# Reordering the first weight group of each feed-forward's second matrix, and moving VectorE's weight split at a norm

## The chip, the cores and the metric

The kernel runs on one core of one Trainium2 chip. Its time is the device time in microseconds (us) of one launch; lower is better. The kernel before was run three times.

## The reference

Sequence 256, model width 1024, everything in float32. The program is a two-layer block followed by one layer of another kind. Cut to what matters here:

```
D_MODEL, SEQ, D_FF, DEPTH = 1024, 256, 2816, 2

def swiglu(x, w_in, w_out):                 # w_in: 1024 x 5632, w_out: 2816 x 1024
    gate, up = split(x @ w_in, 2)
    return (silu(gate) * up) @ w_out

for i in range(DEPTH):
    h = h + 0.5 * swiglu(rms_norm(h, g_ffn1[i]), ffn1_w_in[i], ffn1_w_out[i])
    h = h + mixer_i(rms_norm(h, g_mix[i]))               # i = 0: MLA attention, i = 1: "fox" attention
    h = h + 0.5 * swiglu(rms_norm(h, g_ffn2[i]), ffn2_w_in[i], ffn2_w_out[i])
    gate = sigmoid(rms_norm(h, g_ple[i]) @ ple_w_gate[i])
    h = h + gate * (p[i] @ ple_w_proj[i])
return second_block(h)        # one norm, one wide projection, attention, gates, an output projection
```

So there are four feed-forwards (named f0 to f3 in the kernel), two gated embeddings (p0, p1), nine norms whose result feeds a matrix (n0 to n8), the two mixers and the second block (b2).

## The kernel before

**Stages.** They follow each other in the order n0 f0, n1 mla, n2 f1, n3 p0, n4 f2, n5 fox, n6 f3, n7 p1, n8 b2. The 256 rows are two tiles of 128 (`t` = 0 and 1; "tile 1" and "tile 2" below are t = 0 and t = 1).

**Weights.** Every weight matrix is streamed in groups of 128 x 2048 float32 (1 MB) through a ring of four slots. SyncE fetches a group into `raw`; ScalarE rounds it into `wh` (L943, "high half"); VectorE subtracts to get the remainder `wl` (L1341, the "split"); TensorE then uses both. All groups have one running number `g`, and each engine takes them in that order. SyncE may fetch group g once VectorE has split group g - 4; ScalarE may round group g once TensorE is through with group g - 4. VectorE's place for each split is written out by hand in its own program: `split_to(n)` issues the splits of all groups below n that are not issued yet. Each product is three matmuls: high x high, high x remainder, remainder x high.

**Activations.** `xh` and `xl` are the high half and the remainder of the normalised rows, transposed. For a norm, TensorE transposes eight 128 x 128 blocks of a tile (L544), ScalarE makes the eight `xh` (L979) and VectorE the eight `xl` (`rest`, L1367), each engine going two blocks ahead of the other at most.

**Accumulators.** A fill `q` has one bank for each tile; even and odd fills use the two halves. Before TensorE writes fill q it waits until fill q - 2 has been read: `open_tile(q, t)` waits for the reader of one tile only.

**A feed-forward.** Eleven chunks of the first matrix, each a fill of 256 gate and 256 up columns; ScalarE's silu (L1001) and then VectorE's product `gated` (L1452) read it, and TensorE transposes the result. Then the second matrix: eleven groups, each adding two k blocks of 128 to fills q and q + 1 (columns 0 to 511 and 512 to 1023). Fill q takes the accumulator of chunk 9, fill q + 1 that of chunk 10, which is the last one before it. In `wide_tile` (L515, L516, L519) both fills of a tile are written in turn.

**The order around a norm.** `next_norm` is VectorE's program from the end of a feed-forward: residual of tile 1 (L1432), its eight `xl`, residual of tile 2, `split_to(done[0] + more)`, the eight `xl` of tile 2. `more` is 0 at n1, 2 at n3 and n7, 1 at n5. The two groups ahead are split before the norm. `ple` ends in the same way for n4 and n8, with one split between `embed(1)` and the `xl` of tile 2.

**Who uses the groups next.** At n4, n5 and n8 TensorE runs `first_fill`: all of tile 1 on two groups, with tile 2's transposes ahead of its seventh k block, and then all of tile 2 on the same two groups; the third group comes after both. At n3 and n7 it runs its `ple`: the projection on the first group, tile 2's transposes, and then `wide_stage(g + 1, ...)`, which goes over groups g + 1 to g + 4 for tile 1 and then over the same four for tile 2. There the groups split with `more` = 2 are g + 2 and g + 3.

Of the kernel before, what the change touches and what calls it, by code (L numbers as in the profile page):

```python
# [26 lines left out]
P = 128  # L27
S = 256
NT = S // P
D = 1024  # L30
# [92 lines left out]
def build(nc, I, out):  # L123
    with ExitStack() as ctx:
# [341 lines left out]
        def _(pe):  # L466
# [7 lines left out]
            def open_tile(q, t):  # L474

                if q >= 2:
                    pe.wait_ge(acc_read[q % 2], acc_reads(q - 2) - 1 + t)
# [24 lines left out]
            def wide_tile(g, q, t, ah_, al_, k0, first, last, between=None, x_wait=None):  # L502

                s = g % RING
                for k in range(2):
                    if x_wait:
                        x_wait(t, k0 + k)
                    if between and k == 1:
                        between()
                    xa = ah_[:, k0 + k, t * P:(t + 1) * P]  # L510
                    xb = al_[:, k0 + k, t * P:(t + 1) * P]
                    st, en = first and k == 0, last and k == 1
                    for n in range(2):
                        r = slice(k * D + n * 512, k * D + (n + 1) * 512)
                        pe.matmul(acc(q + n, t), xa, wh[:, s, r], start=st, stop=False)  # L515
                        pe.matmul(acc(q + n, t), xa, wl[:, s, r], start=False, stop=False)  # L516
                    for n in range(2):
                        r = slice(k * D + n * 512, k * D + (n + 1) * 512)
                        mm = pe.matmul(acc(q + n, t), xb, wh[:, s, r], start=False, stop=en)  # L519
                        if en and t == 0:  # L520
                            mm.then_inc(acc_ready, 1)
                if t == NT - 1:
                    mm.then_inc(w_used, 1)

            def wide_stage(g0, q, ah_, al_, kts, k_first=0, x_wait=None, between=None, tiled=False):


                if not tiled:
                    open_acc(q)
                    open_acc(q + 1)  # L530
                last = kts // 2 - 1
                for t in range(NT):
                    if tiled:
                        open_tile(q, t)
                        open_tile(q + 1, t)
                    for j in range(last + 1):
                        if t == 0:
                            wait_group(g0 + j)
                        wide_tile(g0 + j, q, t, ah_, al_, k_first + 2 * j, j == 0, j == last,
                                  between if t and j == last else None, x_wait)  # L540
# [16 lines left out]
            def turn_h(name, r):  # L557

                def work():
                    rows_ready(pe, r, 0)  # L560
                    turn_rows(name, 0)
                return work
# [26 lines left out]
            def ffn(name, nname, r, after, r_after, with_p=None):  # L589

                g0, q0, f0, r0 = PLAN[name]

                def chunk(c, i=0):

                    q, g = q0 + c, g0 + 2 * c
                    open_acc(q, i)
                    for k in range(2):
                        wait_group(g + k, i)
                        tall_group(g + k, q, xh, xl, 4 * k, 4, 512, k == 0, k == 1)
                        if k == 0:  # L600
                            turn_products(c - 1, i)

                def turn_products(c, i=0):

                    b, q = c % 2, q0 + c
                    pe.wait_ge(acc_read[q % 2], acc_reads(q) + 2 * i)
                    if r0[b] + c // 2 > 0:
                        pe.wait_ge(m_read[b], r0[b] + c // 2 + i)
                    for t in range(NT):
                        for k in range(2):  # L610
                            mm = turn(b, slice(k * S + t * P, k * S + (t + 1) * P),
                                      a_n[:, b, t, k * P:(k + 1) * P])
                    mm.then_inc(m_ready[b], 1)

                peel = 3 if g0 == 0 else 1
                first_fill(nname, r, g0, q0)
                for c in range(1, peel):
                    chunk(c)
                with pe.Fori(0, (FCH - peel) // 2) as i:
                    for c in range(2):  # L620
                        chunk(peel + c, i)
                q, g = q0 + FCH, g0 + 2 * FCH
                for c in range(FCH):
                    wait_group(g + c)
                    pe.wait_ge(m_read[c % 2], r0[c % 2] + c // 2 + 1)
                    for t in range(NT):
                        if c == 0:
                            open_tile(q, t)
                            open_tile(q + 1, t)
                        wide_tile(g + c, q, t, ah, al, 2 * c, c == 0, c == FCH - 1,  # L630
                                  turn_h(after, r_after) if t and c == FCH - 1 else None)
                    if c == 0:
                        turn_products(FCH - 1)
                        if with_p is not None:
                            open_m(2, r0[2])
                            pe.wait_ge(p_in, 16 * (with_p + 1))
                            for t in range(NT):
                                for k in range(2):
                                    mm = turn(2, slice(k * S + t * P, k * S + (t + 1) * P),
                                              p_n[:, t, k * P:(k + 1) * P])  # L640
                            mm.then_inc(m_ready[2], 1)
                    if g0 == 0 and c in TABLE_AT:

                        j = TABLE_AT.index(c)
                        pe.wait_ge(const_ready, 1)
                        open_m(3, r0[3] + j)
                        pe.matmul(M[0:H8, 3, :], rb[:, H8 * j:H8 * j + H8], onehot[:, 512 * j:512 * j + 512],
                                  start=True, stop=True).then_inc(m_ready[3], 1)
# [678 lines left out]
        def _(dve):  # L1327
# [26 lines left out]
            def split_to(n):  # L1354
                for g in range(done[0], min(n, NGROUPS)):
                    split(g)
                done[0] = max(done[0], min(n, NGROUPS))

            def rest(name, r, t):

                for k in range(DK):
                    b = 2 * t + k % 2
                    if r + t == 0 and k == 4:
                        split_to(1)
                    dve.wait_ge(xh_done, NT * DK * r + DK * t + k + 1)
                    c = NORM_GAIN[r] + k
                    dve.scalar_tensor_tensor(xl[:, k, t * P:(t + 1) * P], M[:, b, (k // 2) * P:(k // 2 + 1) * P],  # L1367
                                             gains[:, c:c + 1], xh[:, k, t * P:(t + 1) * P].bitcast(F32),
                                             ALU.mult, ALU.subtract).then_inc(m_read[b], 1)
# [65 lines left out]
            def next_norm(name, r, q, g, scale, more=1):  # L1435

                for t in range(NT):
                    residual(q, g, scale, t)
                    if t:
                        split_to(done[0] + more)  # L1440
                    rest(name, r, t)

            def ffn(name, r, after):

# [223 lines left out]
            def ple(name, nname, r, after):  # L1668

                g, q, _, _ = PLAN[name]  # L1670

                def embed(t):
                    for n in range(2):
                        fill = q + 2 + n
                        dve.wait_ge(acc_read[fill % 2], acc_reads(fill) - 1 + t)
                        dve.wait_ge(acc_read[(q + n) % 2], acc_reads(q + n))
                        cols = slice(512 * n, 512 * n + 512)
                        link(dve.tensor_tensor(gate[:, t, cols], gate[:, t, cols], pp[:, t, cols], ALU.mult))
                        e = dve.tensor_tensor(h[:, t, cols], h[:, t, cols], gate[:, t, cols], ALU.add)
                        if n:  # L1680
                            e.then_inc(h_added, 1)

                split_to(g + 5)
                embed(0)
                split_to(g + 7)
                rest(after, r + 1, 0)
                embed(1)
                split_to(done[0] + 1)
                rest(after, r + 1, 1)

            ple("p0", "n3", 3, "n4")
            ffn("f2", 4, "n5")
# [386 lines left out]
```

## Time and profile before

| | us |
|---|---|
| three runs | 1450.80, 1453.61, 1461.57 |
| median | 1453.61 |
| span of the profiled execution | 1454.7 |
| TensorE busy in it | 1399.9 |
| VectorE busy | 814.5 |
| ScalarE busy | 684.7 |

The profiled execution has no time of its own beside the three; its span, first to last instruction, is 1.1 us above the median. Matmuls overlap in the records (about 0.39 us each, one started every 0.23 us), so distances between starts say more than durations.

### The profile page before, as it was taken

To read this page: it belongs to the slowest core of one execution; us is meant where nothing else is said; L and a number is where in the kernel's file an instruction comes from. 1 tells how busy PE (TensorE), PEld (TensorE's weight loads), DVE (VectorE), ACT (ScalarE), POOL (GpSimd) and SP (SyncE) were. 2 spreads that over 40 slices of the span, in tenths; PEclk is the share of its full clock that TensorE was granted. 3 is DMA by queue.
4 is the path that set the end of the run, shared out by engine and by line. 5 is a ranking of instruction groups with operands and counts; after the bars stand their busy time and mean duration, and the time that the engine had idled before them with its cause. 6 is when DMAs were issued, how large, how long until landed. Compare 5 with 4: busy or idle time off the path is not lost.

```text
span 1454.7 us, 18227 instructions
## 1 busy us (share of the span) xinstructions
PE 1399.9 (96%) x6732; PEld 1145.2 (79%) x6732; DVE 814.5 (56%) x1137; ACT 684.7 (47%) x955; POOL 116.1 (8%) x166
## 2 busy tenths in 40 slices
PE   6999998899999999999999999999999999999897
PEld 4888777788888887888888787888887877777675
DVE  4755448675555556555445584555546455545553
ACT  5444336645444447444435454544436443354532
POOL 2000004500000001000003200000001100000500
PEclk9999999899999999999999999999999999999999
DMA  8665535123665644665644512565644744433430
GB/s 256 205 190 177 187 132 175 59 95 114 191 186 178 226 153 141 198 190 185 209 140 146 202 59 95 180 193 179 217 156 159 265 146 144 146 111 95 160 116 29
DMA packets 146530, 232.14 MB, mean 160 GB/s; under 512 B 8776, under 2 KB 102120, under 8 KB 146209
## 3 DMA queue, kind: packets, MB, share of 16 engines
q1 hardware_dynamic: 143584, 222.52, 46.4%
q0 software_dynamic: 2560, 8.58, 2.2%
q8 instruction: 42, 0.69, 0.2%
q10 hardware_dynamic: 320, 0.16, 0.1%
q14 instruction: 24, 0.19, 0.0%
HBM read 230.13 MB, written 1.10 MB: 159 GB/s over the span
## 4 chain that ended last, share of the span: by engine, by line
PE 87%; DVE 6%; ACT 3%; POOL 2%; issue 1%; DMA 1%; SPq 0%; POOLq 0%; DVEq 0%; ACTq 0%
PE acc L485 16%; PE acc L487 16%; PE acc L486 16%; PE acc L515 9%; PE acc L516 9%; PE acc L519 9%; PE misc L544 5%; PE misc L711 2%; PE misc L680 2%; DVE wl L1341 1%; ACT wh L943 1%; PE misc L664 1%; ACT xh L979 1%; DVE xl L1367 1%; PE acc L688 1%
## 5 line engine op out<-in xcount | busy, mean ns | idle before, releaser
L1341 DVE TENSOR_TENSOR wl<-raw,wh 128x2048 fp32r<-128x2048 f32 (+1 forms) x208 | 470.8, 2269 | 283.3 <-ACT wh L943 282.9
L943 ACT ACTIVATE wh<-raw 128x2048 fp32r<-128x2048 f32 (+1 forms) x208 | 391.2, 1888 | 162.9 <-PE acc L519 155.5
L485 PE MATMUL acc<-wh,xh 128*128 128x512 f32 (+2 forms) x1104 | 437.7, 396 | 14.5 <-DVE wl L1341 10.1
L487 PE MATMUL acc<-wh,xl 128*128 128x512 f32 (+2 forms) x1104 | 429.2, 389 | 0.0
L486 PE MATMUL acc<-wl,xh 128*128 128x512 f32 (+2 forms) x1104 | 428.5, 388 | 0.0
L485 PEld LDWEIGHTS acc<-wh,xh 128*128 128x128 f32 x1104 | 209.4, 190 | 58.9 <-DVE wl L1341 9.9
L487 PEld LDWEIGHTS acc<-wh,xl 128*128 128x128 f32 x1104 | 208.9, 189 | 43.4
L486 PEld LDWEIGHTS acc<-wl,xh 128*128 128x128 f32 x1104 | 209.7, 190 | 40.6 <-issue 0.4
L515 PE MATMUL acc<-wh,ah 128*128 128x512 f32 x352 | 139.5, 396 | 2.0 <-DVE a_n L1452 2.0
L516 PE MATMUL acc<-wl,ah 128*128 128x512 f32 x352 | 137.8, 392 | 0.0
L519 PE MATMUL acc<-wh,al 128*128 128x512 f32 x352 | 108.9, 391 | 0.0
L1007 ACT ACTIVATE ah<-misc 128x512 f32 (+1 forms) x44 | 26.3, 598 | 161.2 <-PE misc L544 161.2
L1001 ACT ACTIVATE sg<-acc,rstd 128x256 f32<-128x256 f32 x88 | 41.4, 475 | 100.7 <-PE acc L487 100.6
L1908 POOL TENSOR_SCALAR rstd<-ssq 128x1 f32<-128x1 f32 x20 | 8.7, 435 | 955.6 <-ACT hn L963 955.4
L515 PEld LDWEIGHTS acc<-wh,ah 128*128 128x128 f32 x352 | 66.1, 188 | 20.0 <-issue 6.1
L1459 DVE TENSOR_TENSOR al<-misc,ah 128x512 f32 (+1 forms) x44 | 30.4, 691 | 88.2 <-ACT ah L1007 88.2
L979 ACT ACTIVATE xh<-misc,gains 128x128 fp32r<-128x128 f32 x144 | 45.2, 365 | 71.8 <-PE misc L544 54.5
L519 PEld LDWEIGHTS acc<-wh,al 128*128 128x128 f32 x352 | 66.1, 188 | 14.9
L516 PEld LDWEIGHTS acc<-wl,ah 128*128 128x128 f32 x352 | 66.2, 188 | 13.5
L515 PE MATMUL acc<-wh,xh 128*128 128x512 f32 x160 | 63.9, 399 | 2.0 <-DVE xl L1884 1.4
L516 PE MATMUL acc<-wl,xh 128*128 128x512 f32 x160 | 62.8, 392 | 0.0
L1367 DVE SCALAR_TENSOR_TENSOR xl<-misc,gains,xh 128x128 fp32r<-128x128 f32 x144 | 43.9, 346 | 33.2 <-ACT xh L979 33.2
(269 smaller groups left out, 1423.2 us busy)
## 6 DMA issues: line engine op xcount, KB each, us to landing
raw<-in_ffn_w_in_dram SPq DMA_DIRECT2D x176, 512.0 KB, 4.7
raw<-in_ffn_w_out_dram SPq DMA_DIRECT2D x88, 512.0 KB, 4.4
raw<-in_w_in_dram SPq DMA_DIRECT2D x64, 512.0 KB, 4.7
raw<-in_fox_w_in_dram SPq DMA_DIRECT2D x24, 512.0 KB, 4.2
raw<-in_ple_w_gate_dram SPq DMA_DIRECT2D x16, 512.0 KB, 4.0
win<-bias_by_offset POOLq DMA_DIRECT2D x24, 192.0 KB, 3.3
raw<-in_mla_w_o_dram SPq DMA_DIRECT2D x8, 512.0 KB, 4.0
raw<-in_fox_w_o_dram SPq DMA_DIRECT2D x8, 512.0 KB, 4.4
```

The source lines that it names most:

```text
L485: pe.matmul(dst, hi, rhs_h, start=first, stop=False)
L486: pe.matmul(dst, hi, rhs_l, start=False, stop=False)
L487: return pe.matmul(dst, lo, rhs_h, start=False, stop=last)
L515: pe.matmul(acc(q + n, t), xa, wh[:, s, r], start=st, stop=False)
L516: pe.matmul(acc(q + n, t), xa, wl[:, s, r], start=False, stop=False)
L519: mm = pe.matmul(acc(q + n, t), xb, wh[:, s, r], start=False, stop=en)
L544: return pe.transpose(M[0:rows, b, cols], src, m[:, :])
L943: act.activation(wh[:, s, 0:n], raw[:, s, 0:n], ACT.Copy).then_inc(hi_done, 1)
L979: act.activation(xh[:, k, t * P:(t + 1) * P], M[:, b, (k // 2) * P:(k // 2 + 1) * P], ACT.Copy, scale=gains[:, c:c + 1]).then_inc(xh_done, 1)
L1001: act.activation(sg[:, c % 2, t, :], acc(q, t)[:, 0:256], ACT.Silu, scale=rstd[:, t:t + 1]).then_inc(silu_done, 1)
L1341: dve.tensor_tensor(wl[:, s, 0:n], raw[:, s, 0:n], wh[:, s, 0:n].bitcast(F32), ALU.subtract)\
L1367: dve.scalar_tensor_tensor(xl[:, k, t * P:(t + 1) * P], M[:, b, (k // 2) * P:(k // 2 + 1) * P], gains[:, c:c + 1], xh[:, k, t * P:(t + 1) ...
```

## The change

In each feed-forward, the first group of the second matrix is no longer done by `wide_tile`. A new function writes all of it that goes to fill q, for both tiles, and then all that goes to fill q + 1, and opens each accumulator tile just ahead of its first matmul. The count of matmuls stays the same (24). On VectorE, the split in `next_norm` and the one at the end of `ple` move from ahead of tile 2's eight `xl` to behind them. ScalarE, SyncE and GpSimd keep their programs.

```
+            def wide_first(g, q, ah_, al_):
+                s = g % RING
+                for n in range(2):
+                    for t in range(NT):
+                        open_tile(q + n, t)
+                        for k in range(2):
+                            r = slice(k * D + n * 512, k * D + (n + 1) * 512)
+                            cols = slice(t * P, (t + 1) * P)
+                            mm = products(acc(q + n, t), ah_[:, k, cols], al_[:, k, cols], wh[:, s, r], wl[:, s, r],
+                                          k == 0, False)
+                mm.then_inc(w_used, 1)
...
                 for c in range(FCH):
                     wait_group(g + c)
                     pe.wait_ge(m_read[c % 2], r0[c % 2] + c // 2 + 1)
-                    for t in range(NT):
-                        if c == 0:
-                            open_tile(q, t)
-                            open_tile(q + 1, t)
-                        wide_tile(g + c, q, t, ah, al, 2 * c, c == 0, c == FCH - 1,
-                                  turn_h(after, r_after) if t and c == FCH - 1 else None)
+                    if c == 0:
+                        wide_first(g, q, ah, al)
+                    else:
+                        for t in range(NT):
+                            wide_tile(g + c, q, t, ah, al, 2 * c, False, c == FCH - 1,
+                                      turn_h(after, r_after) if t and c == FCH - 1 else None)
...
                 for t in range(NT):
                     residual(q, g, scale, t)
-                    if t:
-                        split_to(done[0] + more)
                     rest(name, r, t)
+                split_to(done[0] + more)
...
                 split_to(g + 7)
                 rest(after, r + 1, 0)
                 embed(1)
+                rest(after, r + 1, 1)
                 split_to(done[0] + 1)
-                rest(after, r + 1, 1)
```

## Rows read from the trace of the kernel before

**Rows 1.** The page, busy time of the engines.

```profile
PE 1399.9 (96%) x6732; PEld 1145.2 (79%) x6732; DVE 814.5 (56%) x1137; ACT 684.7 (47%) x955; POOL 116.1 (8%) x166
```

**Rows 2.** Waits of TensorE: waiting line and releaser, us in total, times, longest.

```profile
PE acc L485 <- DVE wl L1341: 10.1, 3, 7.4
PE acc L485 <- DVE xl L1367: 3.2, 4, 0.8
PE acc L515 <- DVE a_n L1452: 2.0, 4, 0.5
```

**Rows 3.** Timeline, first to second matrix of f0: start, us, engine, operation.

```profile
143.87 0.39 PE L486 MATMUL acc<-wl,xh 128*128 128x512 f32 x1
144.10 0.39 PE L487 MATMUL acc<-wh,xl 128*128 128x512 f32 x1
144.99 0.47 PE L515 MATMUL acc<-wh,ah 128*128 128x512 f32 x1 [0.50 <-DVE a_n L1452]
145.03 0.48 DVE L1452 SCALAR_TENSOR_TENSOR a_n<-acc,rstd,sg 128x256 f32<-128x256 f32 x1 [0.20 <-ACT sg L1001]
...
150.58 0.60 PE L544 MATMUL misc<-ident,a_n 128*128 128x128 f32 x4
```

**Rows 4.** The page, weight loads of the second matrices' first product.

```profile
L515 PEld LDWEIGHTS acc<-wh,ah 128*128 128x128 f32 x352 | 66.1, 188 | 20.0 <-issue 6.1
```

**Rows 5.** Timeline, norm n4 ahead of f2.

```profile
569.84 2.29 DVE L1341 TENSOR_TENSOR wl<-raw,wh 128x2048 fp32r<-128x2048 f32 x1 [0.67 <-ACT wh L943]
570.24 0.63 ACT L979 ACTIVATE xh<-misc,gains 128x128 fp32r<-128x128 f32 x2 [0.43 <-PE misc L544]
571.31 0.40 PE L487 MATMUL acc<-wh,xl 128*128 128x512 f32 x1
572.05 0.60 DVE L1367 SCALAR_TENSOR_TENSOR xl<-misc,gains,xh 128x128 fp32r<-128x128 f32 x2
...
572.54 0.47 PE L485 MATMUL acc<-wh,xh 128*128 128x512 f32 x1 [0.83 <-DVE xl L1367]
...
575.36 0.39 PE L485 MATMUL acc<-wh,xh 128*128 128x512 f32 x1
```

**Rows 6.** Timelines of VectorE, ScalarE and TensorE, norm n3 ahead of p0.

```profile
537.72 2.29 DVE L1341 TENSOR_TENSOR wl<-raw,wh 128x2048 fp32r<-128x2048 f32 x1 [0.26 <-ACT wh L943]
540.50 2.29 DVE L1341 TENSOR_TENSOR wl<-raw,wh 128x2048 fp32r<-128x2048 f32 x1 [0.49 <-ACT wh L943]
542.71 0.60 DVE L1367 SCALAR_TENSOR_TENSOR xl<-misc,gains,xh 128x128 fp32r<-128x128 f32 x2
...
545.07 0.61 DVE L1367 SCALAR_TENSOR_TENSOR xl<-misc,gains,xh 128x128 fp32r<-128x128 f32 x2 [0.18 <-ACT xh L979]
...
541.61 0.63 ACT L979 ACTIVATE xh<-misc,gains 128x128 fp32r<-128x128 f32 x2
...
545.19 1.91 ACT L943 ACTIVATE wh<-raw 128x2048 fp32r<-128x2048 f32 x1
...
544.06 0.39 PE L515 MATMUL acc<-wh,xh 128*128 128x512 f32 x1
```

**Rows 7.** Timeline of VectorE, norm n5 ahead of fox.

```profile
757.49 0.28 DVE L1341 TENSOR_TENSOR wl<-raw,wh 128x128 fp32r<-128x128 f32 x1
```

**Rows 8.** Timeline of TensorE, the longest idle stretch after the start.

```profile
1382.62 3.78 PE L859 MATMUL acc<-flip,orev 128*128 128x128 f32 x16 [3.99 <-POOL orev L2011]
```

**Rows 9.** Windows: stretch, its length, busy time of each engine, granted TensorE clock, DMA share, GB/s.

```profile
1381.20:1387.80 6.60, 5.18 (x20) 4.90 (x21) 0.73 (x2) 1.36 (x3) 1.36 (x1) 0.50 0.00 1
264.00:268.30 4.30, 1.41 (x10) 0.84 (x9) 1.43 (x3) 1.27 (x3) 4.05 (x7) 1.00 0.56 175
268.50:282.00 13.50, 12.87 (x49) 10.21 (x50) 6.97 (x20) 9.76 (x22) 10.88 (x19) 0.50 0.05 19
1350.50:1353.70 3.20, 3.20 (x5) 1.30 (x4) 2.07 (x4) 1.41 (x3) 0.00 (x0) 0.50 0.00 0
1422.00:1430.00 8.00, 6.35 (x32) 5.03 (x32) 7.93 (x10) 3.00 (x3) 0.00 (x0) 1.00 0.00 0
```

## The prediction, made before the changed kernel was run

> **What bounds the kernel now.** I began with the busy times: TensorE is busy for 1399.9 of 1454.7 us, VectorE for 814.5 [rows 1]. So 55 us are open to any reordering, and only a wait on TensorE's side is worth anything. The list of what TensorE waited for comes next [rows 2]. Two of its entries are this change's targets: four waits of L515 for `a_n`, 0.5 us each, and four waits of L485 for `xl`, up to 0.8 us. The entry above them is a warning: when a weight split is late, TensorE stands still for as long as it takes. (The 10.1 us there are three waits in other places, 7.4 of them at the very start.) Then I read the timelines at the five kinds of place that the diff touches, asking each time which wait ends last, and what VectorE does around it. I measure stalls from matmul start to matmul start, where 0.227 us is the ordinary step (144.10 less 143.87 [rows 3]).
>
> **Part 1, the first group of the second matrix (4 places).** At f0 the last matmul of chunk 10 starts at 144.10 and the first of the second matrix at 144.99, because both accumulators of a tile must be open and the second is still being read by `gated` [rows 3]. The 24 matmuls end where the transposes start, at 150.58. From 144.10 to there is 6.48 us; 25 steps of 0.227 are 5.67. After the change fill q is open already (chunk 9 was read long before), so all 25 steps run at the ordinary pace: 0.80 us gained. The readers of chunk 10 need not hurry: TensorE now asks for fill q + 1 after twelve matmuls, at 144.33 + 2.7 = 147.0, and the second tile's `gated` ends at 145.51 [rows 3]. The split of this group and the `al` of chunk 0 come before `gated` in VectorE's queue, so they are not late either. The other three feed-forwards show the same step of 0.88 us to the first matmul. Sum: 4 x 0.80 = 3.2 us gained. If something else held the first matmul, this would be 0; a loss has no mechanism, since the matmuls, their number and the later waits stay.
>
> One rule speaks against the new order. The Trainium skill ("TensorE: Matmul & The Clock Gate", section "Step-by-step: what each phase is for") says that loading is decoupled from computing so that weights are loaded once and used for several matmuls. `wide_tile` uses one stationary block for four matmuls in a row and the next for two; the new function changes the block more often. By that rule each place would need 8 more loads, at 0.188 us [rows 4] some 1.5 us if nothing hid them. The trace does not agree that there is a saving to lose: 6732 loads stand beside 6732 matmuls [rows 1], so every matmul brings its own load already, and `first_fill`, which has the new order, steps at 0.227 us.
>
> **Part 2, one split moved at n4 and n8 (2 places).** At n4 VectorE starts the split at 569.84, just before ScalarE has the first `xh` of tile 2 (570.24), so the first `xl` of tile 2 is held up until the split is over, and TensorE, done with tile 1 at 571.31, starts tile 2 only at 572.54 [rows 5]. With the split behind, the first `xl` starts at about 570.24 + 0.40 = 570.64 and ends at 571.0, in time for a matmul at 571.54. From 571.31 to the 13th matmul after it (575.36) is 4.05 us; 13 steps are 2.95: 1.1 us gained. n8 shows the same picture with the same step. What is late next? The moved split now runs from about 573.6 (eight `xl` take 3.0 us) to 575.9, and its group is wanted when tile 2 is done, 24 steps after 571.54, at 577.0: 1.1 us to spare, so it costs nothing; without that cover it would cost what it is late by. SyncE may refill the slot 3.8 us later than before, for a group that is needed some 20 us later. Sum: 2 x 1.1 = 2.2 us gained.
>
> **Part 3, two splits moved at n3 and n7 (2 places).** Here the queue matters. Before, VectorE used the time in which TensorE does the projection, and has nothing else to do: it split groups g + 2 and g + 3 at 537.72 and 540.50, and was free for tile 2's `xl` at 542.71, when ScalarE had its first `xh` at about 541.98 [rows 6]. Taking the splits out of the way lets these `xl` start 0.7 us earlier (541.61 + 0.40 = 542.01), and nobody waits for them: TensorE first goes over four groups for tile 1. But it wants group g + 2 already at 544.06 [rows 6]. After the change the last pair of `xl` starts at 545.07 - 0.70 = 544.37 and ends at 544.98; the split of g + 2 takes 2.29, to 547.27; and TensorE follows a VectorE result by about 0.15 us (at n4 the first `xl` starts at 572.05, takes 0.35, and the matmul comes at 572.54 [rows 5]). So it starts group g + 2 at about 547.4 instead of 544.06: a stall of 3.3 us, and about 0.1 for the slower first steps after it, 3.4. Group g + 3 is split by 549.5, wanted at 547.4 + 12 x 0.229 = 550.2; group g + 4, whose rounding at 545.19 moves up with the `xh` [rows 6], is split by 551.8, wanted at 552.9. They cost nothing. The fetches of the two groups that reuse these slots start up to 7 us later, and are wanted ten microseconds after they land. Everything after this place starts from TensorE's matmuls, so the 3.4 us are not given back. Sum: 2 x 3.4 = 6.8 us lost. Bounds: nothing, if VectorE could still find the time before (it can't, as its queue is in order), and 2 x 4.6, if g + 3 and g + 4 use up their slack as well.
>
> **n5 and n1.** At n5 the moved split is the small one, 0.28 us [rows 7], wanted after tile 2: no effect. At n1 `more` is 0, nothing moves.
>
> **The clock after the new stalls.** After the longest idle stretch but that at the start, 3.99 us [rows 8], the granted clock was 0.50, that is 1.2 instead of 2.4 GHz, for the 6.6 us from 1381.2; 5.18 of these were busy, and half of them, 2.6 us, would have been saved at full clock [rows 9]. A stretch with 1.41 busy in 4.30 us, ahead of 268.5, was followed by 13.5 us at 0.50; a shorter low stretch, at 1350.5, cost half of 3.20, 1.6 us [rows 9]. The 8 us from 1422, with a stall of 1.6 us in them, show 1.00 throughout [rows 9]. A stall of 3.3 us lies between, near the upper ones, so I expect a fall at both places. Its price is not shown for a stall of this size: ends 1.6 and 6.4 us (half of 12.87 [rows 9]); I take 2.1, the mean of 1.6 and 2.6, because dense matmuls follow here, as they did there, and not the small ones of attention that followed 268.5. Sum: 2 x 2.1 = 4.2 us lost.
>
> **The sum.** -3.2 - 2.2 + 6.8 + 4.2 = +5.6 us on the span of 1454.7, so 1460.3; the median of the runs lies 1.1 below that span, so the time is 1453.6 + 5.6 = 1459.2 us.
>
> **The rivals.**
> - The clock holds. The stall is shorter than the one at 1378 by 0.7 us, and part of a fall may lie in the stall itself. For both places +1.4, 1455.0 us; for one of two +3.5, 1457.1 us.
> - The faster side: the moved splits at n3 and n7 are not late. This decides itself at 544.06: the split of g + 2 would have to be over by then, so the eight `xl` by 541.8, before TensorE has even finished tile 2's transposes. Against it stands VectorE's order; for it only that the waits of the remaining engines could shift in a way that the rows of before don't show. Gains alone: -5.4, 1448.2 us.
> - A long fall: the low clock lasts as after 268.5, and each costs 6.4: +1.4 + 12.8 = +14.2, 1467.8 us. It decides itself by whether tile 1's three remaining groups (8.2 us of dense matmuls) bring the clock back.
> - Part 1 does nothing, as another wait (group, `al`) stands behind the one removed: +3.2 on the forecast, 1462.4 us. Rows 3 name only `a_n`.
>
> **How the numbers follow.** Chances: forecast with two falls 0.55, one fall 0.20, none 0.08, faster rival 0.06, long falls 0.05, part 1 without effect 0.06. The range leaves out the faster rival and the long falls and takes in the bounds of a fall (1.6 and 3.2 each), the spare slack of part 3 and a few us by which medians of this kernel differ (its three runs lie 11 us apart): 1451 to 1466. About 1%, 14.5 us, is what a measurement of this kernel can tell from no change. All cases lie within it, the long falls at its edge: faster 0.02, same 0.93, slower 0.05.
>
> **What the profile after would show.** The wait of L515 for `a_n` is gone and L515 follows L487 by 0.23 us at four places; L485 no longer waits for `xl` at n4 and n8; and a new wait of L515 for `wl` stands in the list, twice, about 3.2 us each. The windows behind these two show 0.50 for some 3 to 7 us. I would be wrong if the new wait were missing or much longer, if the clock stayed at 1.00, or if the moved split at n4 came later than 577.

## The result, and the profile after

| | us |
|---|---|
| before, median of 8 runs | 1453.53 (1449.02 to 1461.57) |
| after, median of 8 runs | 1459.40 (1455.97 to 1462.17) |
| ratio after to before | 1.0033, 95% interval 1.0019 to 1.0048 |
| forecast | 1459.2 (1451 to 1466) |

The change makes the kernel slower by 0.3 to 0.4%: +5.9 us by the medians, +4.8 us (2.8 to 7.0) by the ratio, which is not the quotient of the two medians. The forecast was +5.6. TensorE's waits in the changed kernel, in the columns of [rows 2], with the names of the new lines (L1354 is the split, L1380 the `xl`):

```profile
PE acc L485 <- DVE wl L1354: 10.6, 4, 7.2
PE acc L515 <- DVE wl L1354: 6.0, 2, 3.0
...
PE acc L485 <- DVE xl L1380: 1.6, 2, 0.8
```

The wait for `a_n` is gone, the wait for `xl` has gone from four times to two (n2 and n6 are left, which the change does not touch), and one entry is new: L515 waits twice, 3.0 us each, for a weight split. Gains and loss stand in this list side by side.

**Part 1, after.** Timeline of the changed kernel at the passage that [rows 3] show, now 0.04 us later because of the kernel's start:

```profile
144.14 0.39 PE L487 MATMUL acc<-wh,xl 128*128 128x512 f32 x1
144.37 0.39 PE L485 MATMUL acc<-wh,ah 128*128 128x512 f32 x1
...
144.40 0.48 DVE L1464 SCALAR_TENSOR_TENSOR a_n<-acc,rstd,sg 128x256 f32<-128x256 f32 x1 [0.50 <-ACT sg L1014]
...
149.87 0.60 PE L557 MATMUL misc<-ident,a_n 128*128 128x128 f32 x4
```

The first matmul of the second matrix starts before `gated` does. From 144.14 to the transposes is 5.73 us; it was 6.48.

**Part 2, after.** The norm n4, as in [rows 5]:

```profile
570.40 0.63 ACT L992 ACTIVATE xh<-misc,gains 128x128 fp32r<-128x128 f32 x2 [0.45 <-PE misc L557]
...
570.80 0.61 DVE L1380 SCALAR_TENSOR_TENSOR xl<-misc,gains,xh 128x128 fp32r<-128x128 f32 x2 [1.48 <-ACT xh L992]
...
571.47 0.39 PE L487 MATMUL acc<-wh,xl 128*128 128x512 f32 x1
571.70 0.39 PE L485 MATMUL acc<-wh,xh 128*128 128x512 f32 x1
...
573.69 2.28 DVE L1354 TENSOR_TENSOR wl<-raw,wh 128x2048 fp32r<-128x2048 f32 x1
...
577.14 0.39 PE L485 MATMUL acc<-wh,xh 128*128 128x512 f32 x1
```

`xl` follows `xh` by 0.40 us, tile 2 follows tile 1 without a gap, and the moved split ends at 575.97, 1.2 us before its group is used at 577.14.

**Part 3, after.** VectorE, ScalarE and TensorE at n3, as in [rows 6] (TensorE's place here is 4.7 us earlier than before):

```profile
537.33 0.61 DVE L1380 SCALAR_TENSOR_TENSOR xl<-misc,gains,xh 128x128 fp32r<-128x128 f32 x2 [4.57 <-ACT xh L992]
...
539.69 0.61 DVE L1380 SCALAR_TENSOR_TENSOR xl<-misc,gains,xh 128x128 fp32r<-128x128 f32 x2 [0.17 <-ACT xh L992]
540.22 6.69 DVE L1354 TENSOR_TENSOR wl<-raw,wh 128x2048 fp32r<-128x2048 f32 x3
...
538.91 0.61 PE L519 MATMUL acc<-wh,xl 128*128 128x512 f32 x2
542.55 0.50 PE L515 MATMUL acc<-wh,xh 128*128 128x512 f32 x1 [3.03 <-DVE wl L1354]
...
544.30 0.63 PE L515 MATMUL acc<-wh,xh 128*128 128x512 f32 x1
544.73 0.63 PE L516 MATMUL acc<-wl,xh 128*128 128x512 f32 x1
```

The bracket behind the first row is the story: VectorE stands idle for 4.57 us, in which it did two splits before, then makes the eight `xl`, then three splits in one block. TensorE starts group g + 2 at 542.55 where 539.36 was its turn: 3.19 us. From 544.30 on it steps at 0.43 instead of 0.23 us. The granted clock is half there (columns as in [rows 9]; the first line is the stall at n3, the third the stretch behind it; the fifth and sixth are the same at n7):

```profile
539.30:542.40 3.10, 0.22 (x1) 0.00 (x0) 2.93 (x4) 3.10 (x4) 0.00 (x0) 1.00 0.00 0
542.60:543.60 1.00, 1.00 (x5) 0.82 (x6) 1.00 (x1) 1.00 (x3) 0.76 (x1) 1.00 0.02 4
543.80:547.10 3.30, 3.30 (x9) 2.55 (x8) 3.10 (x2) 0.00 (x0) 3.22 (x2) 0.50 1.03 294
547.20:550.50 3.30, 3.30 (x16) 2.69 (x15) 0.00 (x0) 1.28 (x1) 0.85 (x3) 1.00 1.03 335
1093.80:1096.90 3.10, 0.23 (x2) 0.00 (x0) 2.92 (x5) 3.10 (x4) 0.00 (x0) 0.97 0.01 3
1096.80:1100.10 3.30, 3.07 (x7) 2.49 (x8) 3.30 (x3) 1.56 (x4) 2.60 (x2) 0.50 0.53 152
```

Nine matmuls fall into the 3.3 us at 0.50, sixteen into the 3.3 us at 1.00.

**An account by place.** The kernels issue the same number of matmuls, so the distance between the same two matmuls can be compared in two traces, place by place. "Rest" is all else of the span.

| profiled kernel | part 1, each of 4 | part 2, each of 2 | n3 | n7 | rest | span |
|---|---|---|---|---|---|---|
| changed | -0.73 to -0.75 | -1.10, -1.09 | +4.85 | +4.56 | -4.8 | -0.5 |
| changed, second execution | -0.73 to -0.75 | -1.10, -1.11 | +5.98 | +4.62 | -2.6 | +2.8 |
| part 1 alone | -0.73 to -0.75 | 0.00, -0.03 | -0.03 | 0.00 | -1.5 | -4.5 |
| part 2 alone | 0.0 | -1.10, -1.09 | -0.01 | +0.05 | -2.7 | -4.8 |
| part 3 alone | 0.0 | +0.01, -0.05 | +4.75 | +5.86 | +0.9 | +11.5 |
| part 1, opened ahead | 0.0 | -0.03, -0.03 | -0.03 | -0.07 | +0.1 | -0.1 |

The profiled execution of the changed kernel has a span 0.5 us under that of before, though the kernel is slower. It was the fastest of its eight (1455.97), and the rest, -4.8, lies in places where nothing was changed: -3.2 between 264 and 330, in the attention, and -1.7 between 1340 and 1390. There the low stretches were shorter in this execution: 10.1 us instead of 13.5 from 267, 3.3 instead of 6.7 from 315, and 3.3 instead of 6.6 from 1383; the one at 1350 [rows 9] is missing:

```profile
267.30:277.40 10.10, 8.98 (x32) 6.78 (x33) 5.75 (x15) 7.85 (x16) 9.53 (x17) 0.50 0.13 46
...
315.10:318.40 3.30, 3.30 (x16) 3.20 (x15) 1.29 (x2) 1.69 (x4) 0.12 (x1) 0.50 0.00 0
...
1383.50:1386.80 3.30, 3.30 (x17) 3.20 (x16) 0.00 (x0) 0.30 (x1) 0.00 (x0) 0.50 0.00 0
```

One profile of each kernel would have said "no loss". The changed places alone cost +4.3 and +5.5 us in the two executions, which agrees with +4.8 by the ratio and +5.9 by the medians.

### The profile page after: what moved, and what is told of

Its sections match the earlier page's. It is cut to its first block, busy times and chain, and to the rows that moved or that the text cites. A ratio compares the mean times of both kernels' runs of the same rounds, so it can differ in the third digit from the quotient of the medians.

```text
span 1454.2 us, 18219 instructions
## 1 busy us (share of the span) xinstructions
PE 1396.1 (96%) x6732; PEld 1143.6 (79%) x6732; DVE 814.4 (56%) x1137; ACT 684.8 (47%) x955; POOL 123.8 (9%) x166
## 4 chain that ended last, share of the span: by engine, by line
PE 86%; DVE 6%; ACT 3%; POOL 2%; issue 1%; DMA 1%; SPq 0%; POOLq 0%; DVEq 0%; ACTq 0%
PE acc L485 17%; PE acc L487 16%; PE acc L486 16%; PE acc L515 8%; PE acc L519 8%; PE acc L516 8%; PE misc L557 5%; PE misc L724 2%; PE misc L693 2%; DVE wl L1354 1%; ACT xh L992 1%; DVE xl L1380 1%; PE misc L677 1%; DMA raw<-in_ffn_w_in_dram 1%; ACT wh L956 1%
## 5 line engine op out<-in xcount | busy, mean ns | idle before, releaser
L1354 DVE TENSOR_TENSOR wl<-raw,wh 128x2048 fp32r<-128x2048 f32 (+1 forms) x208 | 470.5, 2269 | 272.3 <-ACT wh L956 271.9
L485 PE MATMUL acc<-wh,xh 128*128 128x512 f32 (+2 forms) x1104 | 436.3, 395 | 13.9 <-DVE wl L1354 10.6
L515 PE MATMUL acc<-wh,ah 128*128 128x512 f32 x320 | 126.3, 395 | 0.0
L516 PE MATMUL acc<-wl,ah 128*128 128x512 f32 x320 | 125.1, 391 | 0.0
L519 PE MATMUL acc<-wh,al 128*128 128x512 f32 x320 | 99.4, 392 | 0.0
L1920 POOL TENSOR_SCALAR rstd<-ssq 128x1 f32<-128x1 f32 x20 | 12.6, 628 | 951.7 <-ACT hn L976 951.5
L515 PE MATMUL acc<-wh,xh 128*128 128x512 f32 x160 | 65.1, 407 | 8.0 <-DVE wl L1354 6.0
L515 PEld LDWEIGHTS acc<-wh,ah 128*128 128x128 f32 x320 | 60.1, 188 | 15.1 <-issue 2.6
L519 PEld LDWEIGHTS acc<-wh,al 128*128 128x128 f32 x320 | 60.1, 188 | 13.3
L516 PEld LDWEIGHTS acc<-wl,ah 128*128 128x128 f32 x320 | 60.1, 188 | 12.8
L1380 DVE SCALAR_TENSOR_TENSOR xl<-misc,gains,xh 128x128 fp32r<-128x128 f32 x144 | 44.0, 347 | 45.3 <-ACT xh L992 45.3
```

The costliest lines, as they stand in the source:

```text
L485: pe.matmul(dst, hi, rhs_h, start=first, stop=False)
L1354: dve.tensor_tensor(wl[:, s, 0:n], raw[:, s, 0:n], wh[:, s, 0:n].bitcast(F32), ALU.subtract)\
```

## The experiments

All were timed in five rounds against the kernel before on the same chip.

**Part 1 alone.** The kernel before with `wide_first` and nothing else (`...` stands for lines that are the same as in the change).

```
+            def wide_first(g, q, ah_, al_):
...
-                        wide_tile(g + c, q, t, ah, al, 2 * c, c == 0, c == FCH - 1,
...
+                    if c == 0:
+                        wide_first(g, q, ah, al)
```

> The kernel before with the new order of the first group of the second matrix, and nothing else. My theory: the four steps of 0.88 us from the last matmul of chunk 10 to the first of the second matrix become 0.23, and the time falls by 3.0 us (4 x 0.75), to about 1450.5. Rival, the change of weight blocks costs: 8 more loads of 0.188 us at each place, so the gain is halved or gone, and the 24 matmuls no longer step at 0.227. Rival, nothing is gained because the wait comes back at the second accumulator: the time is that of before.

Measured: 1451.30 us against 1453.86, ratio 0.9982 (0.9971 to 0.9993): -2.6 us, and 4 x 0.74 = 2.96 in the trace. The wait is removed, not moved.

**Part 1's order, but opened ahead.** The kernel of part 1 alone with this in `wide_first`:

```
                 for n in range(2):
                     for t in range(NT):
-                        open_tile(q + n, t)
+                        if n == 0:
+                            open_tile(q, t)
+                            open_tile(q + 1, t)
```

> The kernel before with the new order of the first group, but both accumulators of a tile opened ahead of it, as before the change. My theory: the gain of part 1 is the later opening and nothing else, so this has the time of before, within 0.5 us, with the step of 0.88 us back at four places. Rival, the order itself (one bank for six matmuls in a row, or the weight blocks) gains or costs: 0.3 us or more at each place, and another step among the 24 matmuls.

Measured: 1454.57 against 1453.71, ratio 1.0002 (0.9994 to 1.0011). The order is the new one, the wait is back, and so is the time:

```profile
143.98 0.39 PE L487 MATMUL acc<-wh,xl 128*128 128x512 f32 x1
144.87 0.47 PE L485 MATMUL acc<-wh,ah 128*128 128x512 f32 x1 [0.50 <-DVE a_n L1467]
```

So the gain belongs to the later opening, and changing the weight block more often costs nothing here: the four places differ from those of before by 0.01 us at most.

**Part 2 alone.** The kernel before with this:

```
                 embed(1)
-                split_to(done[0] + 1)
                 rest(after, r + 1, 1)
+                split_to(done[0] + 1)
```

> The kernel before with the split moved behind tile 2's remainders at n4 and n8 only. My theory: 2 x 1.2 us gained, 1451; the first matmul of tile 2 follows the last of tile 1 by 0.23 us, and the moved split ends over 1 us before its group is wanted. Rival, the later split is late itself or delays the fetches: no gain, with a new wait of L485 for wl or for a fetch.

Measured: 1451.57 against 1453.86, ratio 0.9992 (0.9980 to 1.0004). By the ratio alone this is not clear of no change; the trace shows 1.10 and 1.09 us at the two places, and no new wait.

**Part 3 alone.** The kernel before with this:

```
                     residual(q, g, scale, t)
-                    if t:
-                        split_to(done[0] + more)
                     rest(name, r, t)
+                split_to(done[0] + more)
```

> The kernel before with the splits moved behind tile 2's remainders at n3, n5 and n7 only. My theory: 2 x 4.9 us lost (a stall of 3.2, slower first steps, and 1.6 for a low clock each), about +9.7 us: 1463. Rival, the stalls alone: +6.5. Rival, the losses and gains of the three parts don't add up since a stall hides in another wait: clearly less than 6.

Measured: 1465.09, ratio 1.0079 (1.0060 to 1.0099): +11.2 us, of which 10.6 at n3 and n7 in the trace (two waits of L515 for the split, 3.0 us each, and low stretches of 3.4 and 6.8 us). The loss is here, and it is more than the stalls. It is also 2 us more than expected: n7 cost 5.86 us, with a low stretch twice as long as the one that 1.6 us stood for.

**Parts 1 and 2, without part 3.** The changed kernel with the lines of the last diff put back. It was timed twice, on two chips.

> The changed kernel with the splits at the feed-forwards' ends put back ahead of tile 2's remainders (norms n3, n5, n7); the ones at n4 and n8 stay behind. My theory: both stalls of 3.2 us and the low clock behind them go, and only the gains are left, 3.0 + 2.4 = 5.4 us: about 1448 us, some 10 us under the changed kernel, and no wait of L515 for wl. Rival, the clock behind the stalls is chance and the loss is the stall alone: 7 us under the changed kernel.

> Parts 1 and 2 once more, beside the kernel with the filler. My theory: 5.2 us under the kernel before (4 x 0.74 + 2 x 1.1, as their profiles show), 1448.5. Rival: part of it is really given back elsewhere, as the first 12 runs (3.6 us under) could say; then it is about 3.5 us under again.

Measured: 1450.26 against 1453.86 (ratio 0.9972, 0.9959 to 0.9984), then 1447.87 against 1454.80 (0.9957, 0.9944 to 0.9971). The expected 5.2 to 5.4 us lie inside both intervals (2.3 to 6.0 us and 4.2 to 8.1 us under the kernel before). Both traces show the same -2.96 and -2.2 at the places and nothing at n3 and n7. What differs between them is the rest, -0.7 and -3.4, the low stretches elsewhere. This version beats both kernels.

**One of the two splits ahead.** In the changed kernel, at n3 and n7:

```
                     residual(q, g, scale, t)
+                    if t and more > 1:
+                        split_to(done[0] + 1)
                     rest(name, r, t)
-                split_to(done[0] + more)
+                split_to(g + 3 + more)
```

> The changed kernel, but at n3 and n7 the first of the two moved splits (group g + 2) stays ahead of tile 2's remainders and only the second (g + 3) is behind. My theory: the stall belongs to g + 2, wanted at 544.06 on the clock of before. g + 3 would be ready 2.3 us after the remainders, at 547.3, and is wanted at 546.8: a stall of about 0.6 us at each place, no fall of the clock, so 1.3 us lost against 5.4 gained: about 1449.5. Rival, the order of the queue does not matter but the sum of work behind does: half of the stall stays, 1.6 us at each place.

Measured: 1450.68 against 1453.71, ratio 0.9979 (0.9965 to 0.9992). VectorE and TensorE at n3:

```profile
533.08 2.29 DVE L1354 TENSOR_TENSOR wl<-raw,wh 128x2048 fp32r<-128x2048 f32 x1 [0.26 <-ACT wh L956]
...
540.29 4.48 DVE L1354 TENSOR_TENSOR wl<-raw,wh 128x2048 fp32r<-128x2048 f32 x2
...
542.62 0.50 PE L515 MATMUL acc<-wh,xh 128*128 128x512 f32 x1 [0.30 <-DVE wl L1354]
```

Most of the loss is gone with one split of two: 0.51 and 0.41 us are left at the two places, where 0.6 was worked out. The rival (half the stall stays, since the work behind is what counts) would have had 1.6 each. What counts here is how long after its own due time a split ends.

**The stall filled.** The changed kernel, with 13 matmuls ahead of the late group that nobody reads. They go to a bank that is free and cleared before its use, so they change no result.

```
                     for j in range(last + 1):
+                        if filler and t == 0 and j == 1:
+                            open_tile(q, 1)
+                            for _ in range(filler):
+                                pe.matmul(acc(q, 1), ah_[:, 0, 0:P], wh[:, g0 % RING, 0:512], start=True, stop=True)
                         if t == 0:
                             wait_group(g0 + j)
```

> The changed kernel with 13 matmuls that nobody uses, put into the two stalls at n3 and n7 (13 x 0.227 = 2.95 us of a stall of 3.2); they write a bank that is cleared before its use. The wait for the split stays where it is. My theory: the granted clock stays at 1.00 behind both places, and the kernel is 2 x 1.7 to 2 x 2.0 us faster than the changed one, some 3.5 us: about 1456. Rival, the low clock costs nothing because other engines set the pace there: the time of the changed kernel. Rival, the filler is itself on the path: slower than the changed kernel.

> The changed kernel once more, as the measure for the other kernels of this call. My theory and every rival: 1459 us, 1.003 of the kernel before. Its clock behind the stalls at n3 and n7 falls in this execution too by my theory (two low stretches of 3 to 7 us); if the falls were chance, they would be missing here.

Measured on the same chip: 1455.31 with the filler (12 runs, 1453.0 to 1458.4), 1460.58 without (9 runs, 1456.8 to 1463.5), ratios 1.0005 (0.9993 to 1.0017) and 1.0040 (1.0027 to 1.0053). First the filled stall and the stretches behind both places in the kernel with the filler, then the stretches in the changed kernel's second execution:

```profile
539.38 3.11 PE L553 MATMUL acc<-wh,xh 128*128 128x512 f32 x13
542.57 0.50 PE L515 MATMUL acc<-wh,xh 128*128 128x512 f32 x1
...
543.80:547.10 3.30, 3.30 (x16) 2.72 (x15) 3.12 (x2) 0.01 (x1) 3.22 (x2) 1.00 0.95 318
1096.80:1100.10 3.30, 3.24 (x14) 2.54 (x14) 3.30 (x3) 1.62 (x4) 2.56 (x2) 1.00 0.55 156
```

```profile
543.90:550.50 6.60, 5.91 (x14) 4.65 (x15) 5.04 (x3) 3.01 (x5) 5.13 (x4) 0.50 0.76 229
...
1100.20:1103.40 3.20, 3.09 (x7) 2.48 (x8) 3.20 (x3) 1.45 (x4) 2.62 (x2) 0.50 0.58 164
```

The late group starts at the same moment as before (542.57 against 542.55), so the stall is the same; only TensorE was not idle in it. The places cost 3.2 and 3.1 us instead of 4.85 and 4.56, or 5.98 and 4.62. That separates the two terms of part 3: 6.3 us for waiting, and 3.1 or 4.3 us (the two executions of the changed kernel) for the clock. The medians give more, 5.3 us, than the trace's places; the difference is within the spread of the rest.

**The same trick in the second block.** Parts 1 and 2, with 17 unused matmuls in the stall of [rows 8]. They go to an accumulator that is overwritten next. What the texts call transposes here are 16 ordinary matmuls of 128 columns against the reversing matrix `flip`.

```
                 if c == 14:
+                    open_acc(q + B2_YBT)
+                    for _ in range(17):
+                        pe.matmul(acc(q + B2_YBT, 0), xh[:, 0, 0:P], xh[:, 0:2, :], start=True, stop=True)
                     pe.wait_ge(o_done, 1)
```

> The kernel of parts 1 and 2 with 17 matmuls that nobody uses (17 x 0.227 = 3.9 us) in the stall of 4.15 us in the second block, where TensorE waits for GpSimd's product; they write an accumulator that is free and overwritten next. My theory: as at n3 and n7, the low clock behind the stall (3.4 to 6.8 us in the traces so far) is gone, so the 16 transposes behind it take 1.75 us and not 3.4, and the kernel is 1.6 to 2.6 us faster than parts 1 and 2 without filler: about 1448. Rival, the transposes do not hold the clock up: it falls a little later, and the time is that of parts 1 and 2.

Measured: 1446.31 against 1454.80, ratio 0.9940 (0.9927 to 0.9954), and 1447.87 for parts 1 and 2 without it on the same chip; the five runs of each do not overlap (1444.8 to 1447.2, 1447.4 to 1449.7). First the timeline with the filler, then without, the clock of each behind:

```profile
1370.86 4.01 PE L923 MATMUL acc<-xh 128*128 128x512 f32 x17
1375.11 2.05 PE L872 MATMUL acc<-flip,orev 128*128 128x128 f32 x16 [0.23 <-POOL orev L2027]
1376.92 0.48 PE L485 MATMUL acc<-wh,xh 128*128 128x512 f32 x1
...
1368.00:1378.00 10.00, 9.77 (x52) 8.08 (x51) 2.79 (x4) 2.07 (x4) 6.90 (x3) 1.00 0.55 197
```

```profile
1374.15 3.78 PE L872 MATMUL acc<-flip,orev 128*128 128x128 f32 x16 [3.99 <-POOL orev L2024]
1377.59 0.77 PE L485 MATMUL acc<-wh,xh 128*128 128x512 f32 x1
...
1372.40:1379.00 6.60, 4.85 (x19) 4.58 (x20) 0.40 (x1) 1.03 (x3) 1.70 (x1) 0.50 0.04 14
```

The 16 matmuls take 1.81 us to the next one instead of 3.44, and from the last matmul ahead of the stall to the same matmul, 52 further on without the filler, it is 14.3 us instead of 16.6: 2.3 us at the place. The medians differ by less, 1.6 us, and the traces show one reason. The eleven profiles without this filler all have a low stretch behind the stall, but not the same one: 6.8 us in five (16.6 to 16.8 us for the distance) and 3.4 us in six (15.8 us). So the filler gives back 2.3 to 2.5 us in one kind of execution and 1.5 in the other, and the profile it is compared with above is of the first kind. This is the fastest version, 8.5 us under the kernel before.

## Why the prediction came out right, and where its terms were off

The mechanism was right: two gains, two stalls, and a low clock behind each stall. That the time met the median to 0.2 us is luck, as the interval of the ratio is 4 us wide and its terms were off by up to 1.1 us each.

| term | forecast | measured at the places |
|---|---|---|
| part 1 | 4 x -0.80 = -3.2 | 4 x -0.74 = -2.96 |
| part 2 | 2 x -1.1 = -2.2 | -2.19 |
| part 3, the wait | 2 x +3.4 = +6.8 | +6.3 (kernel with the filler) |
| part 3, the clock | 2 x +2.1 = +4.2 | +3.1 and +4.3 (two executions) |
| sum | +5.6 | +4.3 and +5.5; medians +5.9 |

- **Part 1.** The mechanism held, and the rival that another wait stood behind the removed one fell. The term was a little too large: I let all 25 steps run at 0.227 us, read from the first matrix, and they take 0.229. My sentence that the new order steps like `first_fill` was wrong by this. The run opened ahead has 0.229 too, so it goes with this stage, not with the order. The rule on loading weights once (the Trainium skill, "TensorE: Matmul & The Clock Gate", section "Step-by-step: what each phase is for") changed nothing here, as the equal counts of loads and matmuls said.
- **Part 2.** Right in place and size, and its cover held: 1.1 us to spare was forecast, 1.2 measured.
- **Part 3, the wait.** Group g + 2 was the victim, and g + 3 and g + 4 kept up. The stall was 3.19 us where I had 3.3: the split starts 0.53 us after the last pair of `xl` does (540.22 against 539.69), and I had let it wait out the pair's 0.61. TensorE then followed the split's end by 0.05 us (540.22 + 2.28 = 542.50, against 542.55), where I had 0.15. The first step behind the stall was slow by 0.1 us (0.34 instead of 0.23), as I took. But about 0.1 came back at group g + 4. Before the change its split ended at 549.42 and held TensorE a little, with 0.32 us from its first matmul (549.50) to the second (549.82); after the change it is early enough. My sentence that nothing is given back was wrong by this, and a place costs 3.2 or 3.1 us, not 3.4.
- **Part 3, the clock.** Falls at both places, as taken; so they were in all three profiles that had both stalls. The price was within its bounds: 1.5 or 1.6 us at four places and 2.8 at two, a mean of 1.9 where I had 2.1. The part that I could only bound was worth a third or more of part 3's loss, and the rival "the clock holds" (1455.0) is what the kernel with the filler measured (1455.3).
- **The price of a low stretch.** I took half of TensorE's busy time in it. Behind the new stalls this comes near, but elsewhere it was too much, as the same stretch of program shows in executions with and without the low clock. The low stretch at 1350 cost 0.8 us and not 1.6 (it is missing in both executions of the changed kernel). The 13.5 us at 0.50 from 268.5 [rows 9] cost 3.5 us and not 6.4 (the profile of part 3 alone shows 1.00 there). So the upper end of 6.4 us, and with it the rival of long falls, was priced too high.
- **The account against the median.** Adding the sum to the median of before was right, adding it to a span would have been misleading. The time of a run lies 1.8 us above its span, so the profiled execution of before was some 3 us slower than the median, not 1.1, and the executions differ by several us in low stretches that have nothing to do with the change.

## What to carry to other kernels

An engine's work that is "in the way" may be filling idle time: before moving it back in an in-order queue, look up when its consumer will want it, at every place that the edit touches. Here the same edit gained 1.1 us at n4 and n8, where the group was wanted only behind tile 2's 24 matmuls, and lost 4.6 to 6.0 at n3 and n7, where it was wanted 12 matmuls (2.8 us) after tile 1 began. Opening an accumulator only when its first matmul needs it cost nothing here and took a wait away. And a stall of TensorE of 3 to 4 us cost more than its length in this kernel: book the low clock behind it too, or fill it with matmuls that nobody reads.

## What the runs showed of the hardware

- A stall of 3.2 us was followed by granted clock 0.50 (1.2 GHz) six times of six, for 3.4 us four times and for 6.8 us twice, and 1.00 came back each time while matmuls ran densely. Behind the same stall with 13 unused matmuls in it the clock stayed at 1.00 both times, and likewise with 17 in a stall of 4.15 us. In the kernels without either a stall at n3 and n7, or with one of 0.4 to 0.5 us, it stayed at 1.00.
- The same stall cost 1.5 us of clock in one execution and 2.8 in another. The low stretch began between 1.0 us ahead of the first matmul behind the stall and 1.2 us after it. Where it began 0.8 or 1.0 us ahead (n3 in the changed kernel's second execution, n7 in part 3 alone) it lasted 6.8 us, in the four other cases 3.4. So most of the stall itself shows 1.00 in the windows; look behind it. The longer stall of the second block (4.15 us) shows the same two kinds in the eleven profiles without its filler. The low stretch began 1.4 to 1.8 us ahead of the first matmul behind the stall in five of them and lasted 6.8 us. It began 0.4 to 1.2 us behind that matmul in the other six and lasted 3.4 us.
- The 13 unused matmuls at n3 ran beside ScalarE's and VectorE's work for 3.1 us, and the late group behind them still started at 542.57, against 542.55 without them.
